# A unit of query weights loaded before the gathers, and a gather ring that starts with five places

## The edit

Of the ring: pq2 is loaded into slot 2, as soon as `a11` has read that slot, ahead of the gathers. The ring starts with the lent half slot for g 0, then slot 1 from g 1 and slot 7 from g 3: five places. Slot 0 joins at g 14, once `cq1b` has read it; slot 2 joins at g 82, in slot 0's stead. GpSimd issues in order, so g 14 and all behind it wait for that step.

Of the gates: those of the first 32 gathers are made in two halves of 16, the first of them before VectorE chooses the second 16 experts; the dots of the first two batches stand within that second choice.

Of the loop of the second block's mixers: all of unit b6 is split before the loop, the sigmoid `gt` moves behind the gelu in piece 3, the addition `tk` moves ahead of the loop, and piece `sel` moves from 4 to 3. Of the end: the idle products (`spare`) that TensorE does between the last batches are left out before the last two.

The diff, without the lists of step names that follow from it:

```diff
...
             ("cq", w_cq[0], 0, None), ("co", rows4(w_co), 4, None), ("o20", w_out2[0], 1, None), ("pq0", w_pq[0], 5, None),
-            ("pq1", w_pq[1], 3, None), ("pq2", w_pq[2], 0, None), ("pq3", w_pq[3], 4, None)):
+            ("pq1", w_pq[1], 3, None), ("pq2", w_pq[2], 2, None), ("pq3", w_pq[3], 4, None)):
         piece(name, src, slot, half)
...
                    *fours("k"), *split_steps("b3"), *twos("va"), *split_steps("b4"), *fours("qb"), *split_steps("b5"), *fours("kv"),
-                   *twos("vb"), "b6.0", "b6.1", "gt"]
+                   *split_steps("b6"), *twos("vb")]
     b_dve_names = ["b0.0", "b0.1", "xs0", "b0.2", *eights("x"), "b0.3", *split_steps("b1"), "lam0", "lam1",
-                   *split_steps("b2"), *split_steps("b3"), *split_steps("b4"), *split_steps("b5"), "b6.0", "b6.1"]
-    pe_pieces = {2: "cmp", 4: "sel", 5: "key", 7: "spread", 9: "score", 14: "turnc", 16: "cmpv"}
-    act_pieces = {3: ["he0"], 4: ["hid"], 6: ["kct", "vc"], 11: ["cexp"], 15: ["pct"]}
-    dve_pieces = {0: ["tk"], 3: ["he1"], 8: ["bd"], 10: ["cs0", "cs1", "cmax", "csub"], 12: ["csum", "crec", "cgate"],
+                   *split_steps("b2"), *split_steps("b3"), *split_steps("b4"), *split_steps("b5"), *split_steps("b6"), "tk"]
+    pe_pieces = {2: "cmp", 3: "sel", 5: "key", 7: "spread", 9: "score", 14: "turnc", 16: "cmpv"}
+    act_pieces = {3: ["he0", "hid", "gt"], 6: ["kct", "vc"], 11: ["cexp"], 15: ["pct"]}
+    dve_pieces = {3: ["he1"], 8: ["bd"], 10: ["cs0", "cs1", "cmax", "csub"], 12: ["csum", "crec", "cgate"],
                   13: ["cval0", "cval1", "cw"]}
...
-    HIGHS = {0: ("b6", (2, 3)), **{2 + q: ("b7", (q,)) for q in range(4)}, **{6 + q: ("b8", (q,)) for q in range(4)},
+    HIGHS = {**{2 + q: ("b7", (q,)) for q in range(4)}, **{6 + q: ("b8", (q,)) for q in range(4)},
              **{10 + q: ("b9", (q,)) for q in range(4)}, 15: ("kv0", (0, 1)), 16: ("kv0", (2, 3)), 19: ("kv1", (0,)), 20: ("kv1", (1,)),
...
-    PART_BETWEEN = 2
+    PART_BETWEEN = 1
...
         evac(kV, "kv", (2, 3, 2, 3))
+        high_quarters(act, "b6", b_act)
         for tt in range(2):
...
             act.activation(VB[:, tt, :], P(6 + tt)[:, 0:280], ACT.Copy).then_inc(*b_act.up(f"vb{tt}"))
-        high_quarters(act, "b6", b_act, range(2))
-        act.wait_ge(*b_act.at("vb1"))
-        act.wait_ge(*b_pool.at("h1"))
-        act.activation(GT, VB[:, :, 256:280], ACT.Sigmoid).then_inc(*b_act.up("gt"))
...
                 act.activation(HE[:, 0, :], P(6)[:, 0:256], ACT.Copy).then_inc(*b_act.up("he0"))
-            elif i == 4:
                 act.wait_ge(*b_pe.at("sel"))
                 act.activation(HID, P(6)[:, 0:64].rearrange("p (b h n) -> p b h n", b=2, h=2), ACT.Gelu).then_inc(*b_act.up("hid"))
+                act.wait_ge(*b_act.at("vb1"))
+                act.activation(GT, VB[:, :, 256:280], ACT.Sigmoid).then_inc(*b_act.up("gt"))
             elif i == 6:
...
             low_quarters(dve, name, b_act, b_dve)
-        low_quarters(dve, "b6", b_act, b_dve, range(2))
+        low_quarters(dve, "b6", b_act, b_dve)
         dve.wait_ge(*own.at())
+        dve.wait_ge(*b_act.at("kv3"))
+        dve.wait_ge(*b_pool.at("h1"))
+        dve.tensor_tensor(KP[:, 0:16, :], kV[:, 0:2, :].rearrange("p g (c l) -> p (g c) l", l=32),
+                          bc(sm["pos"].unsqueeze(1), [128, 16, 32]), ALU.add).then_inc(*b_dve.up("tk"))
...
         def piece_dve(i):
-            if i == 0:
-                dve.wait_ge(*b_act.at("kv3"))
-                dve.wait_ge(*b_pool.at("h1"))
-                dve.tensor_tensor(KP[:, 0:16, :], kV[:, 0:2, :].rearrange("p g (c l) -> p (g c) l", l=32),
-                                  bc(sm["pos"].unsqueeze(1), [128, 16, 32]), ALU.add).then_inc(*b_dve.up("tk"))
-            elif i == 3:
+            if i == 3:
                 dve.wait_ge(*b_pe.at("cmp"))
...
         load_piece(sp, "pq1")
+        sp.wait_ge(*l_pe.at("a11"))
+        load_piece(sp, "pq2")
...
         chunks_evac(act, 1, (0, 3), None, range(8)).then_inc(*l_act.up("x1"))
-        exp_act(act, 0, l_act)
+        exp_first_act(act, 0, l_act)
...
-    GROWS = {0: (2, l_pe.at("a11")), 2: (1, l_pe.at("r01")), 4: (7, l_pe.at("r11")), 62: (5, k_pe.at("q01b")), 72: (3, k_pe.at("q11b")),
-             82: (0, k_pe.at("q21b")), 92: (4, k_pe.at("q31b"))}
+    GROWS = {1: (1, l_pe.at("r01")), 3: (7, l_pe.at("r11")), 14: (0, k_pe.at("cq1b")), 62: (5, k_pe.at("q01b")), 72: (3, k_pe.at("q11b")),
+             82: (2, k_pe.at("q21b")), 92: (4, k_pe.at("q31b"))}
...
     for g in range(256):
-        if g == 6:
-            free = [len(RING)] + free
+        if g == 0:
             RING.append(LENT)
+            free = [0]
         if g == LENT_UNTIL:
-            free.remove(6)
+            free.remove(0)
         if g in GROWS:
...
     def peer_sp(sp):
-        for name, step in (("pq2", k_pe.at("cq1b")), ("pq3", k_pe.at("w1b"))):
-            sp.wait_ge(*step)
-            load_piece(sp, name)
+        sp.wait_ge(*k_pe.at("w1b"))
+        load_piece(sp, "pq3")
         sp.wait_ge(*k_pe.at("q30b"))
...
                 total_pe(pe, 0)
-            if len(SIZES) - 8 <= b < len(SIZES) - 1:
+            if len(SIZES) - 8 <= b < len(SIZES) - 3:
                 spare(pe, 7, 8)
...
-    lent_summed = 1 + max(g for g in range(256) if place_of[g] == 6)
+    lent_summed = 1 + max(g for g in range(256) if place_of[g] == 0)
...
         act.activation(GEL[:, e:e + g1 - g0], DT[:, g0:g1], ACT.Gelu).then_inc(*a_own.up())
-        act.wait_ge(*p_dve.at(f"gates{(g1 - 1) // 32}"))
+        act.wait_ge(*p_dve.at(f"gates0{g0 // 16}" if g0 < 32 else f"gates{(g1 - 1) // 32}"))
         act.wait_ge(*a_own.at())
...
             act.activation(DG[:, g % 8, :], ID64, ACT.Copy, scale=DT[:, g:g + 1]).then_inc(diags, 1)
+
+    def exp_first_act(act, h, steps):
+        v = group_of(BG, 0)[:, h:h + 1, :]
+        act.wait_ge(*p_dve.at(f"sub0{h}"))
+        act.activation(v, v, ACT.Exp).then_inc(*steps.up(f"exp0{h}"))
...
         for b in range(len(SIZES)):
+            if b == 2:
+                exp_first_act(act, 1, p_act)
             if b in DOTTED_AT_SUB[1:]:
...
         top16(dve, S, TS, TIi, [2 * h, 2 * h + 1], nothing)
-        pairs(dve, 0, h, 1, nothing, nothing, nothing)
+        pairs(dve, 0, h, 1, *((dots, dots) if h else (nothing, nothing)), nothing)
         ks = slice(16 * h, 16 * h + 16)
...
+    def shifted_first(dve, h):
+        g, s = (group_of(v, 0)[:, h:h + 1, :] for v in (BG, BS))
+        dve.tensor_tensor(g, s, bc(s[:, :, 0:1], [128, 1, 16]), ALU.subtract).then_inc(*p_dve.up(f"sub0{h}"))
+
+    def gates_first(dve, h):
+        v = group_of(BG, 0)[:, h:h + 1, :]
+        dve.wait_ge(*(p_act if h else l_act).at(f"exp0{h}"))
+        dve.tensor_reduce(gs[:, 0, h:h + 1], v, AX, ALU.add).then_inc(*own.up())
+        dve.wait_ge(*own.at())
+        dve.reciprocal(gs[:, 1, h:h + 1], gs[:, 0, h:h + 1]).then_inc(*own.up())
+        dve.wait_ge(*own.at())
+        dve.tensor_tensor(v, v, bc(gs[:, 1, h:h + 1].unsqueeze(2), [128, 1, 16]), ALU.mult).then_inc(*p_dve.up(f"gates0{h}"))
+
     def gates(dve, n):
         v = group_of(BG, n)
-        dve.wait_ge(*(l_act if n == 0 else p_act).at(f"exp{n}"))
+        dve.wait_ge(*p_act.at(f"exp{n}"))
         dve.tensor_reduce(gs[:, 0, :], v, AX, ALU.add).then_inc(*own.up())
...
         dve.wait_ge(*rms.at("s0"))
+        shifted_first(dve, 0)
         tokens_dve(dve, 0)
+        dve.wait_ge(*l_pe.at("r01"))
+        added(dve, 1, 0, 1).then_inc(*l_dve.up("h10"))
+        gates_first(dve, 0)
         select_first(dve, 1)
-        shifted(dve, 0)
-        for j in range(2):
-            dve.wait_ge(*l_pe.at(f"r{j}1"))
-            added(dve, 1, j, 1 + j).then_inc(*l_dve.up(f"h1{j}"))
-            if j == 0:
-                dots(dve)
-                gates(dve, 0)
+        shifted_first(dve, 1)
+        dve.wait_ge(*l_pe.at("r11"))
+        added(dve, 1, 1, 2).then_inc(*l_dve.up("h11"))
+        gates_first(dve, 1)
         for n in range(1, 8):
...
```

More of the change, by code:

```diff
@@ L1175, in program @@
                     b_act_names.append(f"soft{i}")
-            if unit_done(n)[0] and n != PART_BETWEEN:
+            if unit_done(n)[0]:
                 b_pe_names.append(unit_done(n)[0])
@@ L1181, in program @@
             for half in range(2):
-                if half and n == PART_BETWEEN:
-                    b_pe_names.append(unit_done(n)[0])
                 if half and 4 <= n and n % 2 == 0:
@@ L1313, in piece_pe @@
                             t = mm(pe, P(6 + b)[q, 0:256], KP[r, :, l], w[r, l % 16, :], l < 4, l >= 28)
-                elif i == 4:
+                elif i == 3:
                     pe.wait_ge(*b_act.at("he0"))
@@ L1714, in program @@
         l_act = Steps(sem("l_act"), ["sig00", "sig01", "sig10", "sig11", "x0", "z0", "sqc0", "cqt0", "soft0", "cpt0", "ot0", "p0", "sqs0",
-                                     "qp00a", "qp00b", "s00a", "qp00c", "s00b", "x1", "exp0"])
```

(5 more changed lines are left out.)

## The computation

```python
def peer_ffn(u, w_q, sub_keys, u_tab, v_tab):
    ...
    q = (xt @ w_q).reshape(T, H, 2, PEER_DKEY // 2)
    s = jnp.einsum('thcd,hcnd->thcn', q, sub_keys)
    top_s, top_i = lax.top_k(s, K)
    cand = top_s[:, :, 0, :, None] + top_s[:, :, 1, None, :]
    ...
    best_s, best_j = lax.top_k(cand, K)
    expert = jnp.take_along_axis(cand_i, best_j, axis=-1)
    g = jax.nn.softmax(best_s, axis=-1)
    ...
        act = jax.nn.gelu(einsum('cd,chkd->chk', xc, u_tab[ec]), approximate=False)
        return einsum('chk,chkd->cd', gc * act, v_tab[ec])
```

## Where the time went without the edit

| | |
|---|---|
| time, median of 3 runs | 1556.69 us (1553.98 to 1563.07) |
| profiled execution | 1558.61 us, span 1556.5 us |
| busy share of the span | TensorE 81%, VectorE 48%, ScalarE 30%, GpSimd 18% |
| chain that ended last | DMA 47%, TensorE 36%, VectorE 7%, ScalarE 5%, issue 4%, GpSimd 1% |
| DMA queue of the gathers | 268.45 MB, 41.9% of 16 engines' span |
| DMA queue of the other transfers | 273.84 MB, 42.9% |

### One profiled run, no edit

How to read it: one execution, slowest core, us unless ns; L and a number is a source line. 1 busy time by engine, 2 the same in 40 slices (tenths; PEclk the granted TensorE clock), 3 DMA queues, 4 the chain that set the end, 5 groups by cost and what they waited for, 6 DMA issues and landing times.

```text
span 1556.5 us, 21083 instructions
## 1 busy us (share of the span) xinstructions
PE 1263.8 (81%) x8449; PEld 740.5 (48%) x8449; DVE 742.1 (48%) x1767; ACT 468.5 (30%) x1249; POOL 274.9 (18%) x287
## 2 busy tenths in 40 slices
PE   7999999999999987989999887778755655664556
PEld 7787656665555547967765453244411111111112
DVE  5544212211211116347731766575767676767454
ACT  5832111110000106456632234242323232323222
POOL 0000000000000001000000233334443333433341
PEclk9999999999999998989999989889987786678678
DMA  9448999999999996452461399999999999999996
GB/s 369 163 174 353 426 423 427 424 424 426 424 425 424 425 410 249 169 210 109 163 256 54 128 390 422 418 381 410 420 421 420 421 421 421 421 421 421 422 421 272
DMA packets 64438, 544.09 MB, mean 350 GB/s; under 512 B 6608, under 2 KB 7120, under 8 KB 12368
## 3 DMA queue, kind: packets, MB, share of 16 engines
q1 hardware_dynamic: 26016, 273.84, 42.9%
q0 software_dynamic: 38016, 268.45, 41.9%
q10 hardware_dynamic: 304, 0.39, 0.1%
HBM read 541.61 MB, written 1.05 MB: 349 GB/s over the span
## 4 chain that ended last, share of the span: by engine, by line
DMA 47%; PE 36%; DVE 7%; ACT 5%; issue 4%; POOL 1%; DVEq 0%; SPq 0%; POOLq 0%; ACTq 0%
PE PS L197 34%; DMA AR<-in_uv,CO 26%; DMA AR<-in_w_up 18%; DMA Wk<-in_w_up 3%; DVE AR L2314 2%; PE PS L207 2%; ACT HI L186 1%; POOL AR L2523 1%; DMA XN<-in_uv,CO 1%; ACT Wk L2216 0%; ACT SM L2210 0%; DMA CO<-in_const 0%; ACT AR L1847 0%; ACT RW L2206 0%; DVE XH L950 0%
## 5 line engine op out<-in xcount | busy, mean ns | idle before, releaser
L197 PE MATMUL PS<-AR,Wk 64*64 64x512 f32 (+4 forms) x2288 | 428.7, 723 | 201.1 <-ACT Wk L2216 196.7
L2314 DVE CUSTOM_DVE_ANT_0 AR<-AR,PS 128x1024 f32<-128x1024 f32 x210 | 255.6, 1220 | 188.4 <-DMA AR<-in_uv,CO 186.7
L197 PEld LDWEIGHTS PS<-AR,Wk 64*64 64x64 f32 (+3 forms) x2288 | 119.5, 159 | 454.6 <-ACT Wk L2216 306.8
L2523 POOL DMA_INDIRECT AR<-in_uv,CO x202 | 194.6, 963 | 319.4 <-PE PS L197 277.4
L197 PE MATMUL PS<-AR 128*64 128x256 f32 (+3 forms) x1944 | 222.2, 384 | 18.9 <-DMA AR<-in_w_up 13.6
L197 PEld LDWEIGHTS PS<-AR 128*64 128x64 f32 (+2 forms) x1944 | 138.0, 139 | 110.5 <-issue 21.2
L308 POOL TENSOR_TENSOR ST<-ST 128x2 f32<-128x2 f32 (+3 forms) x14 | 12.6, 903 | 796.7 <-DVE ST L1114 477.7
L2206 ACT ACTIVATE RW<-SM 128x2 f32<-128x2 f32 (+1 forms) x132 | 27.0, 205 | 395.0 <-DVE SM L2314 395.0
L193 DVE TENSOR_TENSOR LO<-AR,HI 128x1024 fp32r<-128x1024 f32 x76 | 91.2, 1245 | 61.0 <-ACT HI L186 61.0
L197 PE MATMUL PS<-Wk,AR 128*128 128x128 f32 (+2 forms) x976 | 116.6, 311 | 4.4 <-DMA Wk<-in_w_up 2.4
L197 PEld LDWEIGHTS PS<-Wk,AR 128*128 128x128 f32 (+1 forms) x976 | 100.8, 179 | 36.3 <-issue 18.1
(11 more groups left out here) (292 smaller groups left out, 1632.7 us busy)
## 6 DMA issues: line engine op xcount, KB each, us to landing
AR<-in_w_gate SPq DMA_DIRECT2D x28, 2048.0 KB, 14.7
AR<-in_w_up SPq DMA_DIRECT2D x27, 2048.0 KB, 14.7
AR<-in_w_down SPq DMA_DIRECT2D x27, 2048.0 KB, 14.7
AR<-in_w_in SPq DMA_DIRECT2D x14, 2048.0 KB, 10.0
Wk<-in_w_up SPq DMA_DIRECT2D x5, 2048.0 KB, 14.8
Wk<-in_w_down SPq DMA_DIRECT2D x5, 2048.0 KB, 14.8
Wk<-in_w_gate SPq DMA_DIRECT2D x4, 2048.0 KB, 14.8
AR<-in_w_pq SPq DMA_DIRECT2D x4, 2048.0 KB, 11.8
```

The costliest lines, as they stand in the source:

```text
L197: return pe.matmul(o, l, r, start=start, stop=stop, skip_group_check=True)
L2314: t = dve.tensor_tensor_reduce(r, r, P(6 if g < 128 else 2, 2), 1.0, 0.0, ALU.mult, ALU.add, DT[:, g:g + 1])
L2523: pool.indirect_dma_start(RING[k], None, uv, bass.IndirectOffsetOnAxis(ap=IDX[:, g:g + 1], axis=0)).then_inc(g_in[k], 16)
```

## Forecast, written ahead of the run

The prediction took the transfers to bound the kernel from the first gather on. It summed +16 us of idle transfers and -10 us of gains to +6 us, predicting 1562 us, 1550 to 1572.

## Timing with the edit

Slower: a run takes 0.74% more time than it did.

| | before | after |
|---|---|---|
| time, median of 9 runs | 1556.69 us (1553.66 to 1563.07) | 1567.2 us (1566.03 to 1568.85) |
| ratio to before | | 1.0074, 95% interval 1.0063 to 1.0085 |
| span of the profiled execution | 1556.5 us | 1565.2 us |
| gather 0 issued | 879.52 us | 875.38 us |
| gather 14 issued | 914.31 us | 934.67 us |

A forecast was written before the change was run, and what follows sets the result against it.

The forecast's parts named there:

- The main cause: At the first gathers: g 14 waits for cq1b, which stands behind the adding of g 12 and 13.
- the loss of the ring: From 881 to 935 us, 14 gathers are 35 us of work in 54: 16 us more of idle transfers.
- the gains: pq2's move 4.9 us, the end 2 us and the loop's start 3 us: together about 10 us.
- the chain between the batches, not the ring, paces the first seven batches: At the first seven batches: cq1b was expected at about 933 us again.
- The lead into the gathers: At the loop's start a table load of 1.3 us and the operation behind it leave the chain: 3 us.
- The two groups of idle products at the end: At the end, two groups of 1.2 us each leave the path; last rows must land, so 2 us.
- pq2 gained 4.7 us: pq2 goes into the empty stretch before the gathers, taking 4.9 us out of the bound one.
- The strongest way to the other side: First seven batches run ahead, cq1b at 922 us, drain costs 5 us, time 1551 us; faster had 0.17.
- that 0.90: The transfers' share in the first 20 us of the gathers, taken as showing that they bound the kernel.

## Afterwards

### Why the forecast of a small loss held, and which step of it failed

**The main cause.** GpSimd issues the gathers in order, and the change puts gather 14 and all behind it after a step of the cross attention (cq1b) which TensorE does only after it has added gathers 12 and 13. So everything in the ring is used up before the next gather starts: GpSimd stands for 18.63 us, and from 921 to 936 us the transfers move nothing. Behind that the transfers run at their limit (421 GB/s, some 400 from 1000 to 1100 us) nearly to the end, so the time is not made up. Two runs show it from both sides: meeting the same wait at gather 19 instead of 14 brought the kernel from 1567.2 to 1554.5 us (12.1 us by the ratios to the kernel before), and the wait put alone into the kernel before, with its seven places, cost 13.8 us. The forecast was 1562 us, a loss of 6 us against the 10.5 of the medians; the direction held, and so did this cause.

**The sum: the loss of the ring forecast at 16 us, measured at 20.4; the gains forecast at 10, measured at 8.9.** By the ratios the whole change costs 0.0074 x 1555 = 11.5 us. The changes of gates, loop and end (the mending), run with the old ring, gain 4.2 us. With the new ring and pq2 loaded late the kernel was 4.7 us slower than with the early load. Between this last kernel and the mending with the old ring, which differ in the ring alone, lie 0.0131 x 1555 = 20.4 us (some 4 us either way by their intervals).

**The step that failed: "the chain between the batches, not the ring, paces the first seven batches".** Cq1b was forecast at about 933 us, as in the kernel before, and came at 934.4; that this fits is luck. Counted from the issue of gather 0, cq1b ends after 53.9 us in the kernel before, 53.2 with the mending and the old ring, and 54.7 in the kernel before with the wait alone added, all with seven places. With five places it ends after 59.0 us in the changed kernel, 58.5 with pq2 loaded late and 58.9 with the wait met at gather 19. So the ring of five paces these batches too and delays cq1b by some 5 us, about as much as the changed kernel's earlier start of the gathers (4.14 us) brings. The way goes by the landings: the second dot product of batch 4 waits for its gather, which was issued only when its place came free. The first line is the issue of that gather in the changed kernel, the second the same with the mending and seven places:

```profile
904.25 0.94 POOL L2540 DMA_INDIRECT XN<-in_uv,CO  x1 [3.58 <-PE PS L197]
```

```profile
896.54 0.94 POOL L2539 DMA_INDIRECT AR<-in_uv,CO  x1 [4.15 <-PE PS L197]
```

That is 28.9 and 22.3 us behind gather 0. The dot product then starts at 910.74 against 905.60 us, and TensorE adds the batch at 913.21 against 908.08.

In the sum the forecast counted 3 us for the earlier start and still left the stretch from the first gather to cq1b at 54 us; but with cq1b held at its time, an earlier start lengthens that stretch by as much and gains nothing. From gather 0 to gather 14 it measured 59.29 us. The 14 gathers in it are 35 us of work at the limit, so 24 us go unused, where the forecast had 19. The other part of that term, 3 us unused in the kernel before, was too small: that kernel moved 382 GB/s from 881 to 935 us, which at 421 would take 49 of the 54 us (my estimate), so 5 us. By the traces the term is then 24 - 5 = 19 us, near the 20.4 of the runs. With the 4.14 us of the start, the 4.7 of pq2 and the 1.85 of the end taken off, some 8 us are left, where the two spans differ by 8.7. Of the 20.4 us, 8.3 stay when the wait is met at gather 19 (20.4 - 12.1): there five places give 327 to 342 GB/s from 880 to 940 us, where seven with the same mending give 405 to 421.

**The lead into the gathers: size right, place wrong.** The forecast gave 3 us for a table load and an operation that leave the path at the start of the mixers' loop. Gather 0 goes out 4.14 us earlier in the trace of the changed kernel; over all six traces it is at 877.7 and 879.5 us with the old loop and at 874.2 to 876.3 with the new one, about 3.5 us apart in the mean. The load and the operation do leave the path, but a wait for a unit of weights comes in their stead, as this row of the changed kernel's timeline shows:

```profile
675.03 3.47 PE L197 MATMUL PS<-AR 64*32 64x256 f32 x64 [4.76 <-DMA AR<-in_ck]
```

At 686 us the changed kernel is only 0.44 us ahead (the same matrix product starts at 686.42 against 686.86 us). The rest comes in the next 20 us: the product that starts at 705.65 us before starts at 701.26 after, 4.39 us ahead. This row is of the timeline of before:

```profile
684.76 2.17 PE L197 MATMUL PS<-AR 128*64 128x8 f32 x16 [2.06 <-ACT AR L1490]
```

The next line is a stretch of before, and the one behind it the same stretch of after.

```profile
685.00:690.00 5.00, 5.00 (x23) 3.88 (x23) 2.84 (x7) 1.14 (x2) 0.00 (x0) 0.50 0.90 387
```

```profile
685.00:690.00 5.00, 3.83 (x27) 2.81 (x26) 2.55 (x7) 3.16 (x11) 0.00 (x0) 1.00 1.00 429
```

Before, TensorE stood 2.06 us until 684.76 us, waiting for a gelu behind its table load (1.28 us from 683.19), and then ran at a granted clock of 0.50, the level of 1.2 GHz, where a product of 512 columns took 0.63 us. After, the gelu comes earlier, TensorE keeps 2.4 GHz (1.00) there, and the same product takes 0.40 us. After has slow spells as well, one beside the wait for the weights (granted clock 0.76 from 672 to 679 us) and one from 698 to 702 us (0.58), but before has two more behind the one shown (0.66 from 694 to 699 us and from 701 to 706). That the clock alone makes these 4 us was not run apart.

**The rest of the sum.** The two groups of idle products at the end gained 1.85 us, forecast 2. pq2 gained 4.7 us, forecast 4.9, with the uncertainty said above. The stretch from gather 14 to the last dot product is 9.84 us shorter after, but this is not a gain beside these: it moves 4.7 MB less at the same rate (415 GB/s after, 416 before). Of these 2.1 MB are pq2, and the rest, I reckon, two to three gathers that were still in flight before when gather 14 was issued; after, none were.

**The strongest way to the other side** was that the early gates let the first batches run ahead and cq1b come at 922 us. With seven places the mending does bring it to 927.4 us, 6.0 us earlier than before. But 5.3 us of that are the earlier start of the gathers. The gates bring the adding of the first batch from 15.7 to 13.7 us behind gather 0, and cq1b only from 53.9 to 53.2: with seven places the chain paces these batches, as the forecast said, and with five the lead is gone.

### What to carry to other kernels

Where one engine issues transfers in order, a wait ahead of one of them holds back all behind it: ask what must be done before that wait ends, and whether the ring empties meanwhile. A place that joins a ring late should join at the first turn at which the old places run out anyway, not sooner; here moving that turn from 14 to 19 was worth 12 us and needed no memory (no other turn was run). And count a load moved out of a bound stretch (4.7 us here) against what it displaces: the two half slots that it held took more. Even with the wait met at gather 19 the new ring gave 1554.5 us, where the old ring with the same mending gave 1551.0, the fastest that was measured.

### What the runs showed of the hardware that was not expected

The share of busy time of the DMA engines did not tell how much they moved. In the changed kernel, with five places, the share from 880 to 920 us was 0.92 to 0.97 and the rate 334 to 367 GB/s; with the mending and seven places it was 1.00 to 1.02 at 405 to 421 GB/s. The number of places alone doesn't set the rate: the kernel before, with seven, had 0.90 at 354 GB/s from 880 us and 0.96 at 359 from 900. The forecast read that 0.90 as nearly full, and missed that the rate was 354. The Trainium skill, "Perfetto Trace Analysis", section "Identifying the Most-Contended Engine", calls occupancy misleading for the 16 DMA engines and judges them by what the memory delivers; the rows here agree.

A short wait of TensorE cost more than itself. In the changed kernel it stood 2.45 and 2.90 us before two batches (4 and 5), and the chain step behind them (cq1a, 32 products) took 5.99 us, where it took 3.84 before; the stretch in which it ran:

```profile
922.00:927.00 5.00, 4.38 (x24) 4.24 (x21) 2.17 (x12) 1.98 (x7) 0.00 (x0) 0.50 0.00 0
```

The granted clock is 0.50 there, 1.2 GHz, and the next such step (cq1b, 32 products of the same shape) at 930.56 us is back at 3.84 us: 2.15 us of the time to the end of cq1b went with the lower clock. Not all of this is new: before, TensorE waits 3.92 us ahead of batch 5, whose products then take 3.5 us at a granted clock of 0.54, where other batches take 1.95. The Trainium skill, "TensorE: Matmul & The Clock Gate", "Part 1: The HAM clock gate", says that the throttled state is the default and that activity releases it; the trace agrees in the fall behind the waits and in the return.
